# Three blocks of 370 to 372 columns in place of four of 278 in a hybrid decoder's in-projection

## What was changed

The last 1112 columns of the mixers' inputs are cut into blocks of 372, 370 and 370 columns instead of 4 x 278. A layer then has 17 blocks and 136 units in place of 18 and 144. The slot numbers of the stage work stay: a table `SLOTS` says which slots each unit carries. In the narrow blocks every third unit carries two slots; outside them a unit carries one. The two banks alternate over the layer's end, as 17 is odd. On ScalarE the evacuations have new places among the stages.

```diff
-NARROW = 278
+NARROW = (3072, 372), (3444, 370), (3814, 370)
 BLOCKS = [("u", N_GATE + c, WB) for c in (0, 1024, 1536, 2048, 512, 2560)]
-BLOCKS += [("u", N_GATE + 3072 + i * NARROW, NARROW) for i in range(4)]
-assert 3072 + 4 * NARROW == N_U
+BLOCKS += [("u", N_GATE + c, w) for c, w in NARROW]
+assert sum(NARROW[-1]) == N_U
...
+SLOTS = [[n] for n in range(48)]
+for _n in range(48, 80, 4):
+    SLOTS += [[_n], [_n + 1], [_n + 2, _n + 3]]
+SLOTS += [[n] for n in range(80, UNITS + 8)]
+assert len(SLOTS) == UNITS
+UNIT_OF = {s: n for n, slots in enumerate(SLOTS) for s in slots}
+N_SLOTS = len(UNIT_OF)
+
+
+def bank_of(l, b):
+
+    return (l * len(BLOCKS) + b) % 2
+
+
...
-    STREAM += [UNITS + j for j, (_which, _, _) in enumerate(PROJ) if _n == {"q": Q_AT, "kv": KV_AT}[_which]]
+    STREAM += [UNITS + j for j, (_which, _, _) in enumerate(PROJ) if _n == UNIT_OF[{"q": Q_AT, "kv": KV_AT}[_which]]]
...
-X_NEXT = {UNITS - 21: 0, UNITS - 13: 1, UNITS - 5: 2}
-EVAC_AT = {(b + 1) * UPB + 2: b for b in range(1, N_INB)} | {14: 0}
+X_NEXT = {N_SLOTS - 21: 0, N_SLOTS - 13: 1, N_SLOTS - 5: 2}
+EVAC_AT = {SLOTS[(b + 1) * UPB + 2][0]: b for b in range(1, N_INB)} | {14: 0}
 
...
-        "mla crs sum, ssd gcol, evac 6, ssd silu 0, ssd exp 0, evac 7, mla cT, ssd xD, ssd exp 1, mla q 0, mla q 1, mla rs 0 sum, "
-        "evac 8, mla kv 0, mla kv 1, mla rs 1 sum, dil rs 0 sum, evac 9, dil rs 1 sum, mla qT, mla kT, evac 10, "
-        "mla rT, mla P 0, ssd rs sum, mla PT 0, mla P 1, evac 11, dil qT, mla PT 1, dil kT, dil P 0, dil PT 0, "
-        "evac 12, dil P 1, dil PT 1, yT 0, yT 1, yT 2, evac 13, yT 3",
+        "mla crs sum, ssd gcol, ssd silu 0, evac 6, ssd exp 0, mla cT, ssd xD, ssd exp 1, mla q 0, evac 7, mla q 1, mla rs 0 sum, "
+        "mla kv 0, mla kv 1, mla rs 1 sum, dil rs 0 sum, evac 8, dil rs 1 sum, mla qT, mla kT, evac 9, "
+        "mla rT, mla P 0, ssd rs sum, mla PT 0, mla P 1, evac 10, dil qT, mla PT 1, dil kT, dil P 0, dil PT 0, "
+        "evac 11, dil P 1, dil PT 1, yT 0, yT 1, yT 2, evac 12, yT 3",
...
@@ SyncE: the side loads of a unit's slots, after its weights
+                    if n >= UNITS:
+                        continue
+                    for n in SLOTS[n]:
+                        side_loads(l, n)
...
@@ TensorE: the banks, and the stages of a unit's slots
-                            acc_t, tok = acc_ps[:, b % 2, t, 0:w], slice(t * P, (t + 1) * P)
+                            acc_t, tok = acc_ps[:, bank_of(l, b), t, 0:w], slice(t * P, (t + 1) * P)
...
-                    now[0] = n
-                    stages(n)
+                    for n in SLOTS[n]:
+                        now[0] = n
+                        stages(n)
...
```

More of the change, by code:

```diff
@@ L518, in squares_back, with side_loads @@
                     sp.dma_start(to[32 * f:32 * f + 32].rearrange("b (i c) -> b i c", i=4), away[f]).then_inc(squares_in[name], 16)
+            def side_loads(l, n):
+                if (l, n) == (0, CONSTS_LOAD):
+                    sp.dma_start(cst[:, 0:C_FR], consts_d[:, 0:C_FR]).then_inc(consts_in, 16)
+                    sp.dma_start(lmask[:, :, :].rearrange("p a b -> p (a b)"), masks_d).then_inc(consts_in, 16)
+                if n in ROWS_LOAD:
+                    i = ROWS_LOAD.index(n)
+                    sp.wait_ge(row_out, 16 * (l + 1))
+                    sp.dma_start(rows[:, 2 * i:2 * i + 2, :], row_d[2 * i:2 * i + 2, :].partition_broadcast(P)).then_inc(row_in[i], 16)
+                for name, (_, _, at) in SQUARES.items():
+                    if n == at + 5:
+                        squares_out(l, name)
+                    if n == at + 7:
+                        squares_back(l, name)
+                if n == PARAMS_LOAD[l]:
+                    if l:
+                        sp.wait_ge(*reached("dve", l - 1)(f"y {GB}"))
+                    sp.dma_start(param_rows[:, :], params_d[l]).then_inc(params_in, 16)
+                if l == 0 and n in X_LOAD:
+                    i = X_LOAD.index(n)
+                    t, c = i // 2, slice(i % 2 * D // 2, (i % 2 + 1) * D // 2)
+                    sp.dma_start(x[:, t, c], x_d.rearrange("o (t p) n -> p (o t) n", p=P)[:, t, c]).then_inc(x_in[i], 16)
             xT_load(sp, 0)
@@ L683, in unit @@
                         hi, lo = (m[:, g % SPLIT, j * w:(j + 1) * w] for m in (w_hi, w_lo))
-                        acc_t = [acc_ps[:, b % 2, t, 0:w] for t in range(T)]
+                        acc_t = [acc_ps[:, bank_of(l, b), t, 0:w] for t in range(T)]
                         tok = [slice(t * P, (t + 1) * P) for t in range(T)]
@@ L712, in unit @@
                             for t in range(T):
-                                last = pe.matmul(acc_ps[:, b % 2, t, 0:w], a_hi[:, k, t * P:(t + 1) * P], lo, start=False, stop=k == KT - 1)
+                                last = pe.matmul(acc_ps[:, bank_of(l, b), t, 0:w], a_hi[:, k, t * P:(t + 1) * P], lo, start=False, stop=k == KT - 1)
                     last.then_inc(unit_used, 1)
@@ L1229, in _ @@
                         xT_hi((n + 2) // 2, l)
[L1230 to L1255, removed]
@@ L1270, in _ @@
[L1270 to L1286, removed]
@@ L1313, in _ @@
-                    if l + 1 < DEPTH and n == UNITS - 3:
-                        xT_hi(0, l + 1)
+                    for n in SLOTS[n]:
+                        if n in X_STATS:
+                            x_stats(X_STATS.index(n))
+                        if l == 0 and n == 13:
+                            sincos()
+                        if n == 13:
+                            act_.preload_act_table_set("natural_log_exp_and_others")
+                        for j in range(4):
+                            if n == Y_SPLIT[j]:
+                                yT(j)
+                        if n in EVAC_AT:
+                            evac(EVAC_AT[n])
+                        if n == slot("gla lr"):
+                            gla_lr()
+                        if n == slot("gla z"):
+                            gla_z()
+                        if n == GLA_AT:
+                            gla_E(0)
+                            gla_E(1)
+                        for i in range(6):
+                            if n == PE_AT[f"gla level {i}"] + 2:
+                                gla_E(i + 2)
+                        if n == slot("gla level 0"):
+                            gla_cross()
+                        if n == 46:
+                            ssd_dt()
+                        if n == 47:
+                            conv_tap3(1)
+                        if n == slot("gla out"):
+                            gla_norm()
+                        if n == 49:
+                            conv_tap3(0)
+                        if n == slot("ssd gcol"):
+                            ssd_gcol()
+                        if n == 53:
+                            act_.preload_act_table_set("silu_and_others")
+                        if n == 54:
+                            ssd_silu(1)
+                        if n == 55:
+                            ssd_row_out()
+                        if n == 56:
+                            mla_c()
+                        if n == 60:
+                            ssd_silu(0)
+                            act_.preload_act_table_set("natural_log_exp_and_others")
+                        if n == 65:
+                            ssd_exp(0)
+                        if n == 71:
+                            ssd_exp(1)
+                        if n == slot("mla cT"):
+                            mla_cT()
+                            ssd_xD()
+                        for i in range(2):
+                            if n == slot(f"mla q {i}", 3 + i):
+                                mla_q(i)
+                            if n == slot(f"mla kv {i}", 3 + i):
+                                mla_kv(i)
+                        if n == 73:
+                            head_sums("mla", 0)
+                        if n == 77:
+                            head_sums("mla", 1)
+                        if n == 80:
+                            head_sums("dil", 0)
+                        if n == 82:
+                            head_sums("dil", 1)
+                        if n == slot("mla qT"):
+                            heads_T("mla qT", mqT)
+                        if n == slot("mla kT"):
+                            heads_T("mla kT", mkT)
+                        if n == slot("mla rT"):
+                            heads_T("mla rT", mrT.rearrange("p a b s -> p (a b) s"))
+                        if n == slot("dil qT"):
+                            heads_T("dil qT", dqT)
+                        if n == slot("dil kT"):
+                            heads_T("dil kT", dkT)
+                        for m in ("mla", "dil"):
+                            for i in range(2):
+                                if n == slot(f"{m} S {i}"):
+                                    probs(m, i)
+                                if n == slot(f"{m} PT {i}"):
```

(231 more changed lines are left out.)

78 lines of the change are left out of this document (2 added, 76 removed).

## The computation

```python
for l in range(DEPTH):                       # DEPTH = 2
    h = _rmsnorm(x, ln_g[l])
    u = h @ w_in[l]                          # 2048 x 6232
    (g_a, g_b, g_c, g_d, a_q, a_k, a_v, a_lr, b_xbc, b_dt,
     c_q, c_kv, c_kr, d_q, d_k, d_v) = _split(u, IN_WIDTHS)
    ...
    y_a = _gla(...) * jax.nn.silu(g_a)
    y_b = _ssd_mixer(b_xbc, b_dt, g_b, ...)
    y_c = _mla(c_q, c_kv, c_kr, ...) * jax.nn.silu(g_c)
    y_d = _dilated_attention(dq, dk, d_v ...) * jax.nn.silu(g_d)
    y = jnp.concatenate([y_a, y_b, y_c, y_d], axis=-1).astype(x.dtype)
    x = x + y @ w_out[l]                     # 2048 x 2048
```

## Where the time went without the edit

| | before |
|---|---|
| time, median of 3 runs (range) | 818.93 us (818.12 to 819.08) |
| span of the profiled execution | 817.1 us |
| TensorE matmul busy (PE) | 810.3 us, 99% |
| TensorE weight load busy (PEld) | 687.8 us, 84% |
| VectorE busy (DVE) | 608.8 us, 75% |
| ScalarE busy (ACT) | 475.5 us, 58% |
| granted TensorE clock | 1.000 (2.4 GHz) |
| chain that ended last | PE 90%, DVE 7%, issue 2%, DMA 1% |
| HBM | 197 GB/s over the span |

### One profiled run, no edit

One profiled execution on the slowest core, in us unless ns is written; L12 is line 12 of the kernel. 1 busy time (PEld: TensorE's weight loads), 2 busy tenths in 40 slices (PEclk: granted clock), 3 DMA queues, 4 the chain that ended last, 5 costly groups with the idle time before them and its releaser, 6 DMA issues.

```text
span 817.1 us, 11301 instructions
## 1 busy us (share of the span) xinstructions
PE 810.3 (99%) x4196; PEld 687.8 (84%) x4196; DVE 608.8 (75%) x1084; ACT 475.5 (58%) x786; POOL 59.1 (7%) x64
## 2 busy tenths in 40 slices
PE   8999999999999999999999999999999999999998
PEld 5888888999888888888888888889998888888886
DVE  6678799877896666678964977979779966665552
ACT  6666544776865576433556465457687575664331
POOL 7100000211400000000000000003014000000000
PEclk9999999999999999999999999999999999999999
DMA  9956544576774757555575655456767647676563
GB/s 329 352 207 210 193 136 148 142 244 182 219 241 160 224 163 232 190 194 188 178 249 188 193 161 181 117 161 169 232 202 235 196 152 212 191 223 214 192 198 112
DMA packets 54807, 161.47 MB, mean 198 GB/s; under 512 B 6304, under 2 KB 12112, under 8 KB 54752
## 3 DMA queue, kind: packets, MB, share of 16 engines
q1 hardware_dynamic: 54240, 160.47, 61.1%
q0 software_dynamic: 192, 0.07, 0.1%
q10 hardware_dynamic: 320, 0.21, 0.1%
HBM read 153.37 MB, written 7.36 MB: 197 GB/s over the span
## 4 chain that ended last, share of the span: by engine, by line
PE 90%; DVE 7%; issue 2%; DMA 1%; ACT 0%; SPq 0%; DVEq 0%; ACTq 0%
PE gemm L704 27%; PE gemm L713 27%; PE gemm L705 26%; DVE arena L1340 3%; DVE w_lo L1379 2%; PE pairs L878 1%; PE pairs L867 1%; PE pairs L854 1%; DMA raw<-in_weights_dram 1%; PE pairs L859 1%; PE pairs L855 1%; PE pairs L825 1%; PE pairs L770 1%; DVE arena L1463 1%; PE pairs L893 1%
## 5 line engine op out<-in xcount | busy, mean ns | idle before, releaser
L1379 DVE TENSOR_TENSOR w_lo<-raw,w_hi 128x1024 fp32r<-128x1024 f32 (+2 forms) x295 | 325.6, 1114 | 153.5 <-ACT w_hi L1018 152.3
L704 PE MATMUL gemm<-w_hi,a_hi 128*128 128x512 f32 (+1 forms) x1144 | 421.2, 374 | 0.5 <-ACT w_hi L1018 0.4
L705 PE MATMUL gemm<-w_hi,a_lo 128*128 128x512 f32 (+1 forms) x1144 | 414.4, 368 | 0.0
L1018 ACT ACTIVATE w_hi<-raw 128x1024 fp32r<-128x1024 f32 (+2 forms) x295 | 281.4, 968 | 209.8 <-PE gemm L713 137.7
L713 PE MATMUL gemm<-w_lo,a_hi 128*128 128x512 f32 (+1 forms) x1144 | 281.7, 368 | 0.2
L704 PEld LDWEIGHTS gemm<-w_hi,a_hi 128*128 128x128 f32 x1144 | 215.2, 188 | 36.3 <-issue 1.5
L705 PEld LDWEIGHTS gemm<-w_hi,a_lo 128*128 128x128 f32 x1144 | 215.3, 188 | 33.1
L713 PEld LDWEIGHTS gemm<-w_lo,a_hi 128*128 128x128 f32 x1144 | 203.3, 188 | 36.6 <-DVE w_lo L1379 1.9
L612 POOL TENSOR_TENSOR st<-st,powers 128x4 f32<-128x4 f32 (+2 forms) x8 | 8.6, 1078 | 428.2 <-ACT arena L1099 213.0
L1051 ACT ACTIVATE u<-gemm,st 128x512 f32<-128x512 f32 (+1 forms) x40 | 22.1, 605 | 17.8 <-PE gemm L713 17.8
L1214 ACT ACTIVATE arena<-arena,st 128x128 f32<-128x128 f32 (+1 forms) x32 | 13.1, 444 | 31.4 <-DVE st L1669 31.4
(11 more groups left out here) (197 smaller groups left out, 627.5 us busy)
## 6 DMA issues: line engine op xcount, KB each, us to landing
raw<-in_weights_dram SPq DMA_DIRECT2D x225, 512.0 KB, 4.2
raw<-in_weights_dram SPq DMA_DIRECT2D x64, 278.0 KB, 3.1
y_squares<-arena SPq DMA_DIRECT2D x6, 512.0 KB, 5.4
arena<-y_squares SPq DMA_DIRECT2D x24, 128.0 KB, 4.1
raw<-in_weights_dram SPq DMA_DIRECT2D x6, 384.0 KB, 3.6
x<-in_x_dram SPq DMA_DIRECT2D x4, 512.0 KB, 6.0
o<-ssd_rows SPq DMA_DIRECT2D x8, 256.0 KB, 5.4
param_rows<-in_params_dram SPq DMA_DIRECT2D x2, 904.0 KB, 7.7
```

The costliest lines, as they stand in the source:

```text
L704: pe.matmul(acc_t[t], a_hi[:, k, tok[t]], hi, start=k == 0, stop=False)
L705: pe.matmul(acc_t[t], a_lo[:, k, tok[t]], hi, start=False, stop=False)
L1018: A_(w_hi[:, g % SPLIT, 0:c], raw[:, g % RAW, 0:c], ACT.Copy).then_inc(hi_done, 1)
L1379: TT(w_lo[:, g % SPLIT, 0:c], raw[:, g % RAW, 0:c], w_hi[:, g % SPLIT, 0:c].bitcast(F32), ALU.subtract).then_inc(split_done, 1)
```

## A guess before measuring

The prediction took TensorE to bound the kernel where the change acts. From 818.9 us it took 2.5 us for fewer, longer matmuls and added 0.4 us for ScalarE's tight place, giving 816.8 us, range 815.6 to 818.6 us.

## On the chip

New time over old: 1.0020, so close to no change.

The changed kernel takes 820.79 us (median of 13 runs, 819.98 to 822.14) against 818.93 us before (13 runs, 818.12 to 820.24). The ratio is 1.0020, with a 95% interval of 1.0013 to 1.0027: slower by 0.2%, where 0.3% faster was forecast.

The account below looks back on a forecast made before the run.

Parts of the forecast that it names:

- TensorE bounds the kernel: Where the change acts: TensorE is busy 99% of the span and its matmuls fill the chain of waits.
- The gain of the longer matmuls: Narrow blocks: 96 fewer matmuls a layer at 12.9 ns fixed each, saving 1.24 us a layer, 2.5 us in all.
- The price of the tight place: After the first projection, evacuation 7 between ScalarE's two copies of the projection: 0.2 us a layer allowed.
- four units of lead: At the tight place: the lead lasts 8.0 us in place of 6.2 us and should absorb most of the delay.
- the banks: At the first projection: evacuation 7 comes between the two copies that free the banks the second projection needs.
- two slots of stage work behind one unit: Around the second projection: with the crowded ScalarE queue, stalls TensorE by 2.2 us or more a layer.
- sentence on the other side: Strongest opposing case: crowded ScalarE queue and doubled slots stall TensorE, kernel takes 820.8 us; slower was given 0.11.

## Looking back

### Why the prediction was wrong

The forecast was 816.8 us, faster by 0.3%, with a range up to 818.6 us; measured were 820.79 us, slower by 0.2%.

**That TensorE bounds the kernel, and that a stall there costs its full length: right.** It is busy 99% of the span before and after. With the slots put apart and the evacuation moved, no stall was left, and the stretches of the narrow blocks in the two layers became shorter by 1.30 and 1.83 us, as the pauses between units had said (1.29 and 1.84 us).

**The gain of the longer matmuls: right in kind, half in size.** The forecast drew a line through the units of 278 columns (1.548 us) and of 512 (2.72 us), found 12.9 ns a matmul beyond the columns, and put the new units at 2.01 to 2.02 us, a saving of 1.24 us a layer. Units of 370 and of 372 columns took 2.04 us, and 32 x 1.548 - 24 x 2.04 = 0.58 us a layer. So the whole prize was 1.15 us and not 2.5. A small fixed cost, got as the difference of two large terms, is not known to 2 or 3 ns a matmul for a width that no row shows, and here they were half of the gain. The Trainium skill, "TensorE: Matmul & The Clock Gate", section "Back-to-back issue gap", gives for an isolated matmul a gap of the columns at 2.4 GHz plus 2.5 ns, and for a stream of weight load and matmul pairs about 131 ns at 512 columns. These traces have 2.72 / 12 = 226.7 ns at 512 columns and a granted clock of 1.000, which is 13.4 ns beyond the columns: the pairs of this kernel run at neither figure.

**The price of the tight place: the wrong step, in size and in cause.** The forecast allowed 0.2 us a layer for ScalarE coming late after the first MLA projection, where evacuation 7 (ScalarE's copy of a finished block out of its bank) now stands between two other copies. Its ground was that four units of lead now last 8.0 us, which absorbs most of it. Measured were 1.29 us lost in the first layer and 1.84 us in the second, against 0.75 and none before: 2.38 us more, twice the real gain of 1.15 us. The lead did not help, because ScalarE has just stood 2.29 us (first layer) and 3.45 us (second) for the weights to arrive. From their arrival to the `w_lo` products of TensorE's unit ahead of the stall there were 4.43 and 3.86 us, where the runs show that ScalarE's work in between needs 5.11 us. Nor was it the banks that held TensorE, as the forecast had it, but `w_hi` both times.

**The main cause of the slower time is that slots 70 and 71 share one unit.** VectorE makes the last E parts of the SSD mixer (the arguments of an exponential) in slot 70, and ScalarE takes their exponential in slot 71. With both on unit 65 ScalarE waits 1.92 us for them in each layer, where it waited 1.00 and 0.40 us with a unit's `w_hi` between, and the next `w_hi` comes too late for TensorE. With these two slots put on units of their own, for ScalarE and VectorE (slots 68 and 69 share one instead), the kernel took 817.97 us, ratio 0.9984 (0.9975 to 0.9992) to the kernel before, and TensorE lost 2.02 us less. What ScalarE needs between the arrival of the weights and the same products of TensorE went from 5.11 to 3.08 us (the latter by one case), less than the 4.43 and 3.86 us that there were. The forecast had "two slots of stage work behind one unit" only in its sentence on the other side, which put the time at 820.8 us; it did not look at which producer and consumer the mapping brings together. That this is the measured time is luck: it was made of the full gain and of stalls of 2.2 us a layer, where half of the gain and an added 1.2 us a layer were measured.

**The evacuation, which the forecast did blame, is the smaller part.** With it alone moved behind both copies of the projection the kernel took 819.90 us, ratio 1.0016 (1.0006 to 1.0026), not clearly different from 1.0020 with the change as it was; in the profile TensorE lost 1.11 us less. The second of the two stalls, before the kv projection, was gone and the first was not. With the slots apart and the evacuation in its old place it cost nothing in the first layer; in the second, where the weights had kept ScalarE 4.67 us, a first stall of 0.51 us and a second of 0.61 us were left. With the evacuation moved as well both were gone, but in that profile the weights also came 0.76 us earlier, which by itself accounts for the first. So the two causes are not independent sums: 1.02 us of ScalarE's work between two copies is free when ScalarE is ahead, and cost TensorE some 0.6 us in each layer in which it was already late.

**The balance.** Stalls +2.38 us, pace -1.15 us, together +1.23 us; the narrow stretches of the two profiles differ by +1.44 us. Some 0.1 us a layer is not accounted for. The medians differ by 1.86 us, so 0.4 us of the measured difference is outside the narrow stretches of this pair of profiles. With the slots apart and the evacuation later the same change takes 817.42 us, ratio 0.9981 (0.9972 to 0.9989): a gain of 0.2%, made of the pace and of the stall of 0.75 us that the kernel before had there as well.

Left open: why the weights arrive late at this place in every version (2.63 to 4.67 us of ScalarE's longest wait in the second layer, 2.93 us in the kernel before), and why by 1.2 us more in one than in another. Neither was tried. The arrival decides how much of the shared unit's price is paid, so it is a part of the cause that no run set out to change.

### What to carry to other kernels

When a timetable is mapped onto fewer, longer units, look at each pair of slots that falls together: a producer on one engine and its consumer on another lose the unit of work that lay between them and become a wait. Price that wait against the time that the feeding engine has from the arrival of its own input to the need of the engine that it feeds. A lead counted in buffers does not give this time at a place where the feeder has just waited. And when the gain is some nanoseconds a matmul, measure the new width before believing a line through two others.

### What the runs showed of the hardware that I had not expected

The time of a unit of 12 matmuls does not grow evenly with the width. By the distance of starts, with the line through 278 and 512 beside it:

| columns | measured us | line us |
|---|---|---|
| 356 | 1.945 | 1.938 |
| 360 | 1.97 | 1.958 |
| 368 | 2.01 | 1.998 |
| 370 | 2.04 | 2.008 |
| 372 | 2.04 | 2.018 |
| 376 | 2.08 | 2.038 |
| 380 | 2.075 | 2.059 |
| 384 | 2.08 | 2.079 |

376, 380 and 384 columns cost the same, and so do 370 and 372. Neither the plain line nor rounding up to a multiple of 8 fits all of them; 278 and 512 lie on the line by its making. The largest excess, at 376, is 0.04 us a unit, some 3.5 ns a matmul.
